# Scattering the expert outputs two pairs at a time: y of each tile in its own buffer, 128 rows per product

**Profiler page.** One profiled execution on the slowest core, in us unless ns is written; L12 is line 12 of the kernel. 1 busy time (PEld: TensorE's weight loads), 2 busy tenths in 40 slices (PEclk: granted clock), 3 DMA queues, 4 the chain that ended last, 5 costly groups with the idle time before them and its releaser, 6 DMA issues.

```text
span 1190.5 us, 22277 instructions
## 1 busy us (share of the span) xinstructions
PE 1153.3 (97%) x8905; PEld 697.3 (59%) x8907; DVE 345.7 (29%) x900; ACT 299.7 (25%) x709; POOL 54.9 (5%) x90
## 2 busy tenths in 40 slices
PE   8999999999999999999999999999999999999995
PEld 6875755555555555554787648555555555555552
DVE  0335512222122212221523556221222222222214
ACT  1454212222121212221314533122221212122212
POOL 1341000000001000000011000000000010000000
PEclk9999999999999999999999999999999999999998
DMA  9934899999999999999980558999999999999995
GB/s 372 420 156 164 311 416 420 427 427 429 428 427 428 395 429 428 429 427 422 417 357 1 226 232 338 415 420 429 428 428 428 429 418 397 405 427 429 427 426 216
DMA packets 39174, 447.96 MB, mean 376 GB/s; under 512 B 4288, under 2 KB 4672, under 8 KB 10176
## 3 DMA queue, kind: packets, MB, share of 16 engines
q1 hardware_dynamic: 38384, 442.25, 89.1%
q10 hardware_dynamic: 720, 4.73, 1.0%
HBM read 445.91 MB, written 1.05 MB: 375 GB/s over the span
## 4 chain that ended last, share of the span: by engine, by line
PE 88%; DMA 8%; DVE 2%; issue 1%; ACT 1%; DVEq 0%; SPq 0%; ACTq 0%
PE bank L1259 18%; PE bank L1282 17%; PE bank L1316 17%; PE bank L820 8%; PE bank L839 8%; PE bank L1324 5%; PE bank L878 4%; DMA ring<-in_w_gate 4%; DMA ring<-in_w_down 3%; PE bank L1135 2%; PE bank L1289 2%; PE bank L854 1%; PE bank L1158 1%; PE bank L1034 1%; PE bank L1045 1%
## 5 line engine op out<-in xcount | busy, mean ns | idle before, releaser
L1282 PE MATMUL bank<-ring,work 128*64 128x256 f32 x1952 | 225.0, 379 | 7.4 <-issue 7.4
L1259 PE MATMUL bank<-ring,work 128*64 128x256 f32 x1984 | 227.8, 382 | 4.2 <-DMA ring<-in_w_gate 4.2
L1316 PE MATMUL bank<-ring,work 128*32 128x512 f32 x1904 | 222.0, 595 | 0.2
L1259 PEld LDWEIGHTS bank<-ring,work 128*64 128x64 f32 x1984 | 137.8, 137 | 115.6 <-issue 41.9
L1282 PEld LDWEIGHTS bank<-ring,work 128*64 128x64 f32 x1952 | 144.2, 137 | 77.3 <-issue 11.6
L1978 DVE SCALAR_TENSOR_TENSOR yhalf<-bank,gcol,yhalf 128x512 fp32r<-128x512 f32 x124 | 93.2, 751 | 214.2 <-ACT yhalf L1604 214.2
L1604 ACT ACTIVATE yhalf<-bank,gcol 128x512 fp32r<-128x512 f32 x124 | 85.4, 689 | 181.2 <-PE bank L1316 181.2
L1970 DVE TENSOR_TENSOR work<-work,bank 128x256 f32<-128x256 f32 x64 | 27.0, 422 | 353.9 <-PE bank L1282 353.9
L1316 PEld LDWEIGHTS bank<-ring,work 128*32 128x32 f32 x1904 | 57.0, 109 | 117.3 <-issue 109.2
L1446 ACT ACTIVATE work<-bank 128x512 f32<-128x512 f32 (+4 forms) x177 | 78.0, 441 | 96.4 <-PE bank L820 41.7
L1446 ACT ACTIVATE back<-bank 128x128 fp32r<-128x128 bf16 x64 | 17.8, 278 | 275.9 <-PE bank L1231 275.9
(11 more groups left out here) (186 smaller groups left out, 823.5 us busy)
## 6 DMA issues: line engine op xcount, KB each, us to landing
ring<-in_w_gate SPq DMA_DIRECT2D x62, 2048.0 KB, 15.1
ring<-in_w_down SPq DMA_DIRECT2D x56, 2048.0 KB, 16.1
ring<-in_w_up SPq DMA_DIRECT2D x54, 2048.0 KB, 16.6
ring<-in_w_up SPq DMA_DIRECT2D x14, 1024.0 KB, 9.5
ring<-in_w_in_b SPq DMA_DIRECT2D x3, 3072.0 KB, 19.9
ring<-in_w_out SPq DMA_DIRECT2D x4, 2048.0 KB, 13.0
ring<-in_w_down SPq DMA_DIRECT2D x7, 1024.0 KB, 10.7
home<-in_w_gate SPq DMA_DIRECT2D x4, 1024.0 KB, 15.9
```

Of the source, the lines that this page charges most:

```text
L1259: last = pe.matmul(gate_bank[slots_of(e), 0:HID], xg[:, k, slots_of(2 * j + e)], w[e][:, k, :], start=(k == 0), stop=(k == KT - 1))
L1282: last = pe.matmul(up_bank[slots_of(e), 0:HID], xg[:, k, slots_of(2 * j + e)], w[e][:, k, :], start=(k == 0), stop=(k == KT - 1))
L1316: last = pe.matmul(yb[half][rows_of(t, e), :], hT[b][:, f, slots_of(e, t)], w[e][:, f, half * 512:half * 512 + 512], start=(f == 0), stop= ...
```

**Timings so far.**

- median of 3 runs: 1192.35 us (1191.45 to 1195.4)
- the profiled execution: 1192.37 us, span 1190.5 us, mean granted clock 0.995
- PE busy: 1153.3 us, 97% of the span
- PEld, DVE, ACT, POOL busy: 697.3, 345.7, 299.7, 54.9 us
- scatter products (L1324): 504, together busy 75.7 us
- moved by DMA: 447.96 MB, mean 376 GB/s

**Reference program.**

```
xt = x.reshape(256, 1024)
aff = sigmoid(xt @ w_router)                 # 64 experts
eidx = ...                                   # the 8 chosen experts of each token, by groups
gates = aff[eidx] / sum * 2.5
for each expert e, its tokens xb:
    h = silu(xb @ w_gate[e]) * (xb @ w_up[e])    # hidden width 256
    y = h @ w_down[e]                            # width 1024
routed[token] += gate * y
out = routed + (silu(xt @ ws_gate) * (xt @ ws_up)) @ ws_down
```

**Modification.** Pairs are scattered by twos, as a quad: pairs 0 and 1 of an octet, and pairs 2 and 3. `yhalf` becomes two buffers, one per tile; the second lies on `apart`, once that has been used. An odd pair's `down` writes its tiles in the other order (`rows_of` with `odd`), so that tile 0 has rows 0 to 63 from the even pair and rows 64 to 127 from the odd one. `scatter_quad` then has 8 products of 128 rows for two pairs, instead of 16 of 64. It stands in the units of odd j; those of even j have neither scatter nor `turn_back`. Pairs 0 and 1 of a layer, pair 30 and pair 31 are still scattered by 64 rows. `y_out` has to write each tile's 64 rows by an instruction of its own: four on ACT and four on DVE per pair, where there were two and two. `one_hot`, `turn_back`, `back_out` and `slot_gates` run once per quad, with one or two wider instructions (three for `one_hot`, two products and two transposes for `turn_back`, one copy of 256 columns, two gate sums). POOL makes `own_block` with four more small instructions at the start of the program. The load of `apart` signals another semaphore, and its place in SP's order stays. DVE's `y_out` is changed as ACT's is.

```diff
+QUAD = 4
+QUADS = NE // QUAD
...
-        yhalf = over("yhalf", [P, 2, D], work_at + 4 * 5120, F32R)
...
-        back = [over(f"back{i}", [P, P], work_at + 4 * (8192 + P * i), F32R) for i in range(OCT_PAIRS)]
-        hot_tile = [over(f"hot_tile{i}", [P, TT, 2 * TILE_SLOTS], work_at + 4 * (8704 + 64 * i), BF16) for i in range(2)]
+        back = [over(f"back{i}", [P, TT, P], work_at + 4 * (8192 + TT * P * i), F32R) for i in range(OCT_PAIRS // 2)]
+        hot_tile = [over(f"hot_tile{i}", [P, TT, QUAD * TILE_SLOTS], work_at + 4 * (8704 + P * i), BF16) for i in range(2)]
...
+        apart_at = nc.sbuf_base
         apart = sb("apart", [P, FT, D])
+        yhalf = [over(f"yhalf{t}", [P, 2, D], at, F32R) for t, at in enumerate((work_at + 4 * 5120, apart_at))]
...
-                def turn_back(U, e, b):
-                    pe.wait_ge(s_("hot_ready"), U + 1)
-                    pe.wait_ge(s_("back_ready"), U + 1)
-                    pe.wait_ge(s_("gcol_ready"), U + 1)
-                    hots = hot_tile[b][:].rearrange("p t s -> p (t s)")
-                    product(banks[1][:, 128:140], [(hots, gparts[:, :, bass.ds(e, 2), :].rearrange("p t e i -> p t (e i)"))])
-                    pe.transpose(banks[1][:, 0:64].bitcast(BF16), hots, ident_bf[:]).then_inc(s_("hot_used"), 1)
+                def turn_back(Q, e, q):
+                    pe.wait_ge(s_("hot_ready"), Q + 1)
+                    pe.wait_ge(s_("back_ready"), Q + 1)
+                    pe.wait_ge(s_("gcol_ready"), Q + 1)
+                    for t in range(TT):
+                        hots = hot_tile[q][:, t, :]
+                        product(banks[1][:, P + 12 * t:P + 12 * t + 12],
+                                [(hots, gparts[:, t, bass.ds(e, QUAD), :].rearrange("p e i -> p (e i)"))])
+                        last = pe.transpose(banks[1][:, 64 * t:64 * t + 64].bitcast(BF16), hots, ident_bf[:])
+                    last.then_inc(s_("hot_used"), 1)
...
-                def rows_of(t, e=None):
+                def rows_of(odd, t, e=None):
+                    t = t ^ odd
...
-                def scatter_half(half, b):
+                def scatter_half(half, q, odd, place_of_tile):
                     for n in range(2):
                         for t in range(TT):
-                            pe.matmul(sums[2 * t + half][:], back[b][rows_of(t), :],
-                                      yhalf[rows_of(t), n, half * 512:half * 512 + 512], start=False, stop=False)
+                            rows = rows_of(odd, t)
+                            pe.matmul(sums[2 * t + half][:], back[q][rows, t, :],
+                                      yhalf[place_of_tile[t]][rows, n, half * 512:half * 512 + 512], start=False, stop=False)
                 def scatter_end(i):
...
-                def scatter(U, b):
+                def scatter(U, q, odd, place_of_tile):
                     pe.wait_ge(s_("y_parted"), 2 * U + 2)
                     for half in range(2):
-                        scatter_half(half, b)
-                def unit(r, o, j, place=3, last=False, kept=False, kept_before=False, shared=None):
+                        scatter_half(half, q, odd, place_of_tile)
+                def scatter_quad(U, q):
+                    pe.wait_ge(s_("y_parted"), 2 * U + 2)
+                    for half in range(2):
+                        for t in range(TT):
+                            for n in range(2):
+                                pe.matmul(sums[2 * t + half][:], back[q][:, t, :], yhalf[t][:, n, half * 512:half * 512 + 512],
+                                          start=False, stop=False)
...
-                        scatter(U - 2, j - 2)
-                        down(U - 1, 1 - b, 2 * O + (j - 1) // 2, O + 1, U + 1, False, False)
+                        scatter_quad(U - 2, 0)
+                        down(U - 1, 1 - b, 2 * O + (j - 1) // 2, O + 1, 2 * O + 2, False, False, r)
                         up(U, j, rs, kept, r, place, by_halves=True)
-                        scatter(U - 1, j - 1)
+                        scatter(U - 1, 1, 0, (0, 1))
                         turn_h(U)
                         down_last(r, U, b)
...
                     up(U, j, rs, kept, r, place)
-                    if place > 1:
-                        scatter(U - 2, (j - 2) % OCT_PAIRS)
-                    turn_back(U + 1, OCTET * o + 2 * j + 2, 1 - b)
+                    if place in (2, 3) and early:
+                        scatter(U - 2, 0, b, (0, 0))
+                    elif b == 1 and not early:
+                        scatter_quad(U - 2, 1 - j // 2)
+                    if b == 1:
+                        turn_back(2 * O + j // 2 + 1, OCTET * o + 2 * j + 2, 1 - j // 2)
                     turn_h(U)
                     if shared in (0, 1):
...
                     if ahead:
-                        gather(O + 1, U + 2)
+                        gather(O + 1, turned, hTs=U + 2)
                     if place > 0:
-                        down(U - 1, 1 - b, 2 * O + (j - 1) // 2, O + 1 + ahead, U + 2, kept_before, place == 2)
+                        down(U - 1, 1 - b, 2 * O + (j - 1) // 2, O + 1 + ahead, turned, kept_before, place == 2, r)
...
+        def tile_rows(j):
+            half = P // TT
+            return [(slice(h * half, (h + 1) * half), h ^ j % 2, 2 * (j // 2) + (h ^ j % 2)) for h in range(2)]
...
-                def y_out(U, j):
-                    act.wait_ge(s_("gcol_ready"), U + 2)
+                def y_out(O, j, early):
+                    U = O * OCT_PAIRS + j
+                    act.wait_ge(s_("gcol_ready"), 2 * O + j // 2 + 2)
                     for half in range(2):
+                        part = slice(half * 512, half * 512 + 512)
                         act.wait_ge(s_("down_done"), 2 * U + half + 1)
-                        act.activation(yhalf[:, 0, half * 512:half * 512 + 512], yb[half][:], ACT.Copy, scale=gcol[:, j:j + 1])\
-                           .then_inc(s_("y_first"), 1)
+                        for rows, t, g in tile_rows(j):
+                            last = act.activation(yhalf[0 if early else t][rows, 0, part], yb[half][rows, :], ACT.Copy,
+                                                  scale=gcol[rows, g:g + 1])
+                        last.then_inc(s_("y_first"), 1)
...
-                    back_out(U + 1, (j + 1) % OCT_PAIRS)
+                    if j % 2 == 1:
+                        back_out(2 * O + j // 2 + 1, 1 - j // 2)
                     hT_out(U, j % 2)
                     if shared in (0, 1):
                         shared_out(shared, r)
                     if j == OCT_PAIRS - 1:
                         gathered(O + 1)
-                    if not first:
-                        y_out(U - 1, (j - 1) % OCT_PAIRS)
+                    if j > 0:
+                        y_out(O, j - 1, early and j < 3)
+                    elif not early:
+                        y_out(O - 1, OCT_PAIRS - 1, False)
...
-                def one_hot(U, e, b, r):
-                    dve.wait_ge(s_("hot_used"), U + 1)
-                    equal(hot_tile[b][:], slots_in_tile, e, 2, r).then_inc(s_("hot_ready"), 1)
+                def one_hot(Q, e, q, r):
+                    dve.wait_ge(s_("hot_used"), Q + 1)
+                    dve.wait_ge(s_("slots_set"), r + 1)
+                    for t, place, first, n in ((0, 0, 0, QUAD), (1, 0, 2, 2), (1, 2, 0, 2)):
+                        shape = [P, n, TILE_SLOTS]
+                        slots = slots_in_tile[:, t, :].rearrange("p (u s) -> p u s", u=1).broadcast_to(shape)
+                        ranks = rank[:, t, bass.ds(e + first, n)].rearrange("p (e o) -> p e o", o=1).broadcast_to(shape)
+                        dst = hot_tile[q][:, t, place * TILE_SLOTS:(place + n) * TILE_SLOTS]
+                        last = dve.tensor_tensor(dst.rearrange("p (e s) -> p e s", e=n), slots, ranks, ALU.is_equal)
+                    last.then_inc(s_("hot_ready"), 1)
...
-                def slot_gates(U, j):
-                    dve.wait_ge(s_("back_ready"), U + 2)
-                    dve.scalar_tensor_tensor(out=slot_parts[:].rearrange("p b i -> p (b i)"), in0=banks[1][:, 128:140], scalar=1.0,
-                                             in1=own_block[:].rearrange("p b i -> p (b i)"), op0=ALU.mult, op1=ALU.mult,
-                                             accum_out=gcol[:, j:j + 1]).then_inc(s_("gcol_ready"), 1)
+                def slot_gates(Q, q):
+                    dve.wait_ge(s_("back_ready"), Q + 2)
+                    for t in range(TT):
+                        last = dve.scalar_tensor_tensor(out=slot_parts[:, t, :], in0=banks[1][:, P + 12 * t:P + 12 * t + 12], scalar=1.0,
+                                                        in1=own_block[:, t].rearrange("p e i -> p (e i)"), op0=ALU.mult, op1=ALU.mult,
+                                                        accum_out=gcol[:, 2 * q + t:2 * q + t + 1])
+                    last.then_inc(s_("gcol_ready"), 1)
...
```

(21 more changed lines are left out.)

93 lines of the change are left out of this document (52 added, 41 removed).

**Predicted.** PE and weight transfers take turns as the limit; PE counts only in units 15 to 19 (+1.80 us) and behind pair 31's gate (+0.71). That is +2.51 per layer, +5.0 in all: 1197.4 us, range 1196.0 to 1200 (chance 0.62).

**After the run.** The edit hardly moved the run time (+0.39%).

The changed kernel takes 1197.04 us, the median of 9 runs (1195.64 to 1199.2), and the kernel before in the same comparison 1191.73 us, also of 9 (1190.06 to 1195.4). The ratio is 1.0039, with a 95% interval from 1.0028 to 1.005: slower, by 5.3 us, and by more than the run to run scatter explains. The profiled execution took 1196.8 us with a span of 1195.1 us, against 1192.37 and 1190.5.

The account below looks back on a forecast made before the run.

Parts of the forecast that it names:

- Which stretches count: PE's time counts only in units 15 to 19 (338.02 to 412.47 us) and behind 558.77; elsewhere it goes into waits.
- The wide product: Scatter product of 128 rows takes 0.225 us, a quad 1.90 where two pairs took 2.26.
- rival C: Wide scatter products take 0.283 us each: +4.95 us per layer, 1202.3 us in all; chance 0.07.
- Rival B: Wide scatter products take 0.150 us each: 1192.6 us, or 1188.7 if the even units' wait is absent too; chance 0.04.
- Loads under products of the same rows: In the wide scatter, weight loads were expected to overlap products of the same rows, against the Trainium skill's rule.
- rival D: Wide scatter loads don't overlap products, 0.225 + 0.084 us each: +6.85 us per layer, 1206.1 us; chance 0.03.
- The even unit: Without a scatter, `turn_h` still costs 0.65 us, mostly waiting for DVE, so the unit saves 0.57 us, not 1.22.
- rival A: The wait replacing the scatter doesn't show, or the transfer gap doesn't grow: 1194.8 us, or 1193.8; chance 0.24.
- The odd unit: Wide scatter and two turnings back take 2.11 us from up to `turn_h`: +0.89 us.
- The gather of pair 15: In unit 15 the gather's second chunk waits for `gcol_ready`, after a wider copy and second gate sum: +0.27 us.
- The gap: The pause in weight transfers before SP's issue at 412.47 us, behind down of pair 18, grows by 1.80 us.
- Up of pair 15 at the same time: Up of pair 15 (338.02 us) was to start unchanged; the forecast is wrong if it moves.

Follow-up runs that it names:

- e3: Kernel before plus twelve products of zeros per layer, four in each of three units ahead of pair 15: 1192.46 us, ratio 0.9994.
- e4: Kernel before plus twelve products of zeros per layer, all in the unit of pair 16: 1199.11 us, ratio 1.0052.
- e6: Kernel before plus three products of zeros in a layer's last unit, between scatter(29) and down(30): 1194.93 us, ratio 1.0013.
- e1: Changed kernel with the quad as sixteen 64-row products instead of eight of 128: 1685.41 us, ratio 1.4125, with 96 units instead of 64; only its first layer is readable.
- e2: Changed kernel with the previous pair's down ahead of `turn_h` in units of even j: 1198.34 us, ratio 1.0039 to the kernel before.
- e5: Changed kernel with `y_out` back to two 128-row instructions each on ACT and DVE per pair (sums wrong): 1198.22 us, ratio 1.0045 to the kernel before.
- e7: Kernel before with the shared expert's last products moved from unit 19 to unit 20, behind down of pair 18: 1195.01 us, ratio 1.001.

**Why the prediction was right, and where it was off.**

The forecast was 1197.4 us against 1197.04 measured, and the case with the largest chance is the one that came. By its steps:

- **Which stretches count.** Right, and tested by experiment: e3 and e4 put the same work on either side of the border, for 0 and 2.4 us per layer; e6 does it for the end.
- **The wide product.** 0.225 us was forecast, 0.232 measured; the quad 1.90, measured 1.97. Mis-sized by 0.07 per quad. The sign that the prediction named for it, busy time over count near 0.225, came out at 0.266, since that figure has the run-in of each group in it; by the sign alone the product would have looked closer to rival C's 0.283. The reason given, that the halves ran side by side already, is what e1 shows directly: 0.1 us between wide and narrow. Rival B (0.150) and rival C (0.283 each) both fall with it.
- **Loads under products of the same rows.** The wide products start 0.232 us apart. Their loads are busy 39.9 us in 224, 0.178 each, so load and product can't stand one behind the other in 0.232. At pair 15 the third load starts at 341.354 us, 3 ns behind the start of the second product. The Trainium skill, "TensorE: Matmul & The Clock Gate", Part 3, Packing small matmuls, says that loads overlap running matmuls only with another row group. The trace disagrees for these products, and the outcome of 1206.1 us that hung on it (rival D) didn't come.
- **The even unit.** A wait of 0.59 or 0.60 us for DVE, and -0.53 and -0.50 for units 16 and 18 against -0.57. e2 shows it from the other side: with down in that place a unit without scatter saves 1.17 us. So rival A, whose point was that the wait doesn't show, falls too.
- **The odd unit.** 2.15 us from up to `turn_h` against a forecast of 2.11: +0.93 in unit 17 and +0.91 in unit 19, where +0.89 was said.
- **The gather of pair 15.** +0.27 forecast. Unit 15 grew by 1.12, of which 0.93 are the odd unit's, so the gather has about +0.20.
- **The gap.** Up of 15 to the issue grew by 1.93 us, forecast +1.80. The error is the sum of the small ones above: three odd units at +0.03 each, two even ones at +0.06, the gather at -0.07.
- **Pair 31.** PE was to wait 0.8 us still for its gate, and waited 0.57 and 0.35. The step holds, with less to spare than said.
- **The end.** +0.77 and +0.76 against +0.71: the wide product's pace again.
- **`y_out`.** Costed at nothing, and e5 confirms it to 0.1 us, at the duration assumed (64 rows as long as 128).
- **Up of pair 15 at the same time.** It came 0.61 us sooner in the first layer, and 0.62 us later counted from the end of the first layer, in the second. The prediction had named a move of this point as a sign against it. But kernels that are alike up to there (before, e4, e6, e7) have it anywhere from 338.02 to 339.66 in the first layer, and from 359.24 to 361.28 in the second, so neither move is more than what executions differ by.

The forecast's total profits from signs that cancel. Its terms give 5.02 us, the measured ones 2 x (1.94 + 0.77) = 5.4, less 0.4 for the stretch from gate 20 to gate 31, which had been taken as fixed. That the two totals lie 0.4 us apart is luck besides: the forecast stood on 1192.35 us for the kernel before, which took 1191.73 beside the changed kernel and 1193.08 and 1193.16 beside the others. What was forecast is the difference, +5.0 us against +5.3.

Three expectations of the experiments missed more than the prediction did. e1: the width's own worth was set too high. e2: I counted the wait that goes and not what stood behind down: the copies on ACT's queue, and the weights of down itself, which land 1.2 us after up of pair 30 is done. e7: I took the gap to be worth its length in both directions, and it is only in one.

**What to carry to other kernels.**

Before giving a packed product its full width, look whether the narrow ones already ran side by side: their group's busy time over the count against the mean of one tells (0.150 against 0.418 us here, well under half; for the wide products, which run one at a time, it is 0.266 against 0.408). Then only the fixed part of a group is saved, and moving work together leaves a hole where it stood; what the work covered there (here 0.6 us of a wait for DVE) has to be found first. And where PE and transfers take turns as the limit, find the stretches in which PE's time counts, and sum the change only over those: this one saved PE 6.4 us of busy time and was paid for by five units out of 32 and a layer's last one.

**What the runs showed of the hardware that I had not expected.**

- An ACT or DVE instruction over 64 partitions takes as long as over 128: 683 and 750 ns against 689 and 751, at 512 columns. I had assumed it; no row of before showed it.
- Eight 128-row products with a load each start 0.232 us apart, and sixteen of 64 rows with as many columns, which run by twos, start 0.230 us apart from couple to couple (1.97 us against 2.07 in all).
- A gap in the transfers that grows by 1.9 or 2.55 us moves gate of pair 31 by as much, less 0.1 to 0.3, but where SP's issue behind the gap comes 1.6 us sooner, that gate doesn't start sooner (e7).
- The sixteen landings of one transfer of 2 MB lie 1.8 to 4.2 us apart at pair 31, and PE waits for the last. In e7 the first came 1.5 us sooner and the last did not. Why is open.
